# RWKV mixer: the first of a layer's four triangular substitutions moved from GpSimd to VectorE

## The edit

In each layer the substitution of head pair 0 runs on VectorE, directly behind `begin(0)`, with the same shapes and the same order of operations. GpSimd runs those of head pairs 1 to 3. The counts of two semaphores go from four to three a layer.

```diff
-                   rw_logs=8, ..., rw_w=4, rw_inv=4, ...
+                   rw_logs=8, ..., rw_w=3, rw_inv=3, ...
@@ GpSimd
                 def substitution(n):
 
-                    gp.wait_ge(S["rw_w"], told("rw_w", l, n + 1))
+                    gp.wait_ge(S["rw_w"], told("rw_w", l, n))
...
                 off_blocks(0)
                 for n in range(4):
-                    substitution(n)
+                    if n:
+                        substitution(n)
                     if n < 3:
                         off_blocks(n + 1)
                     own_blocks(n)
@@ VectorE
                 def begin(n):
 
-                    dve.transpose(W.rearrange("p j a i -> p j (a i)"), Cc).then_inc(*tells("rw_w"))
+                    dve.transpose(W.rearrange("p j a i -> p j (a i)"), Cc).then_inc(*(tells("rw_w") if n else step()))
+
+                def substitution():
+
+                    dve.wait_ge(*last())
+                    flat = W.rearrange("p j a i -> p (j a i)")
+                    for a in range(2):
+                        dve.memset(flat[:, 16 * a:512:33], 1.0).then_inc(*step())
+                    dve.wait_ge(*last())
+                    for i in range(1, 15):
+                        more = 15 - i
+                        t = term[:, 0:2 * more * i].rearrange("p (j a k) -> p j a k", j=more, a=2)
+                        tt(t, W[:, i + 1:16, :, i:i + 1].to_broadcast([128, more, 2, i]),
+                           W[:, i, :, 0:i].unsqueeze(1).to_broadcast([128, more, 2, i]), mult).then_inc(*step())
+                        dve.wait_ge(*last())
+                        tt(W[:, i + 1:16, :, 0:i], W[:, i + 1:16, :, 0:i], t, add).then_inc(*step())
+                        dve.wait_ge(*last())
 
                 def inverses(n):
 
-                    dve.wait_ge(S["rw_inv"], told("rw_inv", l, n + 1))
+                    if n:
+                        dve.wait_ge(S["rw_inv"], told("rw_inv", l, n))
...
                 grams(0)
                 begin(0)
+                substitution()
                 for g in (2, 3):
                     logs(g)
                     keys(g)
```

More of the change, by code:

```diff
@@ L341, in step_kernel @@
                    gla_z=14, gla_osq=4, gla_rstd=4, rw_lora=1, rw_kksq=4, rw_kkr=4,
-                   rw_logs=8, rw_exps=8, rw_terms=8, rw_empty=1, rw_cc=4, rw_off=4, rw_w=4, rw_inv=4, rw_zt=4, rw_zc=4, rw_zn=4, rw_h=8, rw_q=8, rw_bonus=4,
+                   rw_logs=8, rw_exps=8, rw_terms=8, rw_empty=1, rw_cc=4, rw_off=4, rw_w=3, rw_inv=3, rw_zt=4, rw_zc=4, rw_zn=4, rw_h=8, rw_q=8, rw_bonus=4,
                    rw_ysq=4, rw_yr=4, shifted=15, branch_merged=16)
```

## What the kernel has to compute

```python
def rwkv7_scan(r, decay, k, v, a_vec, b_vec, s0):
    def step(s, inp):
        rt, wt, kt, vt, at, bt = inp
        sa = jnp.einsum('bhij,bhj->bhi', s, at)
        s = s * wt[:, :, None, :] + sa[..., None] * bt[:, :, None, :] + vt[..., None] * kt[:, :, None, :]
        return s, jnp.einsum('bhij,bhj->bhi', s, rt)
    ...
```

## Where the time went without the edit

| | |
|---|---|
| median of 3 runs | 2135.07 us (2134.82 to 2139.51) |
| profiled execution, its own time | 2129.12 us |
| span of its profile | 2127.0 us |
| TensorE (PE) busy | 1960.8 us, 92% |
| VectorE (DVE) busy | 1015.1 us, 48% |
| ScalarE (ACT) busy | 820.4 us, 39% |
| GpSimd (POOL) busy | 147.1 us, 7% |
| chain that ended last | PE 77%, DVE 9%, ACT 9%, issue 2%, DMA 1%, POOL 0% |

### Profiler output for the unedited kernel

How to read it: one execution, slowest core, us unless ns; L and a number is a source line. 1 busy time by engine, 2 the same in 40 slices (tenths; PEclk the granted TensorE clock), 3 DMA queues, 4 the chain that set the end, 5 groups by cost and what they waited for, 6 DMA issues and landing times.

```text
span 2127.0 us, 37889 instructions
## 1 busy us (share of the span) xinstructions
PE 1960.8 (92%) x16403; PEld 1602.0 (75%) x16403; DVE 1015.1 (48%) x1755; ACT 820.4 (39%) x1308; POOL 147.1 (7%) x325
## 2 busy tenths in 40 slices
PE   6899899987999898999989999999699999899998
PEld 3799445645776598999979975456377769899998
DVE  0326435866753354434333444187767446443432
ACT  2533545343433335333234344253434344533321
POOL 2000000005220000000000000000322100000000
PEclk9999999998999999999999999999889999999999
DMA  6543324310212333443443432333010024344342
GB/s 227 180 121 109 105 77 132 104 60 2 87 56 81 133 120 99 119 132 101 124 134 102 129 104 82 126 122 100 25 42 23 3 69 135 100 119 136 104 123 84
DMA packets 267932, 214.42 MB, mean 101 GB/s; under 512 B 7225, under 2 KB 259544, under 8 KB 267512
## 3 DMA queue, kind: packets, MB, share of 16 engines
q1 hardware_dynamic: 264816, 204.41, 31.6%
q0 software_dynamic: 2736, 7.54, 1.1%
q10 hardware_dynamic: 216, 0.06, 0.0%
HBM read 209.10 MB, written 2.88 MB: 100 GB/s over the span
## 4 chain that ended last, share of the span: by engine, by line
PE 77%; DVE 9%; ACT 9%; issue 2%; DMA 1%; PEldq 1%; PEld 0%; ACTq 0%; POOL 0%; DVEq 0%; SPq 0%; POOLq 0%
PE bank L555 11%; PE bank L557 11%; PE bank L556 11%; PE bank L611 8%; PE bank L606 7%; PE bank L975 5%; PE bank L1159 3%; PE bank L1161 3%; PE bank L1160 3%; PE bank L617 2%; PE bank L515 2%; PE bank L814 2%; ACT h L1341 1%; PE bank L915 1%; DVE scr_rounded L1774 1%
## 5 line engine op out<-in xcount | busy, mean ns | idle before, releaser
L557 PE MATMUL bank<-scr_rounded 128*128 128x384 f32 (+1 forms) x1312 | 443.1, 338 | 0.0
L555 PE MATMUL bank<-scr_rounded 128*128 128x384 f32 x672 | 231.5, 344 | 37.3 <-DVE scr_rounded L1779 35.6
L557 PEld LDWEIGHTS bank<-scr_rounded 128*128 128x128 f32 (+1 forms) x1312 | 248.8, 190 | 1.0
L611 PE MATMUL bank<-h,ring 128*128 128x384 f32 x640 | 232.1, 506 | 15.1 <-ACT gtmp L1324 9.4
L556 PE MATMUL bank<-scr_rounded 128*128 128x384 f32 x672 | 229.7, 342 | 0.0
L1774 DVE TENSOR_TENSOR scr_rounded<-ring,scr_rounded 128x2048 fp32r<-128x2048 f32 (+1 forms) x64 | 136.1, 2126 | 189.3 <-ACT scr_rounded L1332 188.5
L555 PE MATMUL bank<-scr_rounded,gate_rounded 128*128 128x384 f32 (+1 forms) x640 | 214.0, 334 | 4.4 <-DVE scr_rounded L1774 4.4
L556 PE MATMUL bank<-scr_rounded,gate_rounded 128*128 128x384 f32 (+1 forms) x640 | 213.8, 334 | 0.0
L611 PEld LDWEIGHTS bank<-h,ring 128*128 128x128 f32 x640 | 117.6, 193 | 97.3 <-issue 27.6
L606 PE MATMUL bank<-ring,scond 128*2 128x256 f32 x768 | 176.0, 382 | 9.4 <-DVEq L350 5.0
L1774 DVE TENSOR_TENSOR scr_rounded<-ring,gate_rounded 128x2048 fp32r<-128x2048 f32 (+3 forms) x64 | 130.2, 2034 | 104.9 <-ACT gate_rounded L1332 104.3
(11 more groups left out here) (381 smaller groups left out, 3340.8 us busy)
## 6 DMA issues: line engine op xcount, KB each, us to landing
ring<-in_w_in_dram SPq DMA_DIRECT2D x56, 1024.0 KB, 5.2
ring<-in_w_ada_dram SPq DMA_DIRECT2D x48, 1024.0 KB, 5.2
ring<-in_w_ffn_in_dram SPq DMA_DIRECT2D x88, 512.0 KB, 5.1
ring<-in_w_ffn_out_dram SPq DMA_DIRECT2D x32, 704.0 KB, 4.4
ring<-in_w_out_dram SPq DMA_DIRECT2D x8, 1024.0 KB, 5.0
ring<-in_w_po_a_dram SPq DMA_DIRECT2D x4, 1024.0 KB, 6.3
ring<-in_w_po_b_dram SPq DMA_DIRECT2D x4, 1024.0 KB, 5.5
ring<-in_w_po_c_dram SPq DMA_DIRECT2D x4, 1024.0 KB, 5.0
```

Of the source, the lines that this page charges most:

```text
L555: pe.matmul(o, w_hi[:, k, :], right[0][k], start=k == 0, stop=False)
L557: ins = pe.matmul(o, w_lo[:, k, :], right[0][k], start=False, stop=k == nk - 1)
L611: ins = pe.matmul(b[:, 0:T], w[:, k, 128 * (j % 2):128 * (j % 2) + 128], h[:, k, :], start=k == 0, stop=k == KD - 1)
```

## Timing with the edit

Run time went up by 0.67%.

| | before | after |
|---|---|---|
| median of 4 runs each | 2134.95 us | 2149.03 us (2147.54 to 2150.4) |
| ratio | | 1.0067, 95% interval 1.0053 to 1.008 |
| profiled execution, its own time | 2129.12 us | 2150.40 us |
| span of its profile | 2127.0 us | 2148.6 us |
| PE busy (16403 matmuls in both) | 1960.8 us | 1971.6 us |

The change makes the kernel 0.67% slower, 14.1 us by the medians. The two profiled executions stand further apart than that, 21.6 us by their spans: the profiled one of before is 5.1 us faster than the fastest of its four runs (2134.26 us), and that of after is the slowest of its own. So the parts are measured inside a stage, and the total is taken from the medians.

A forecast was written before the change was run, and what follows sets the result against it. The prediction took VectorE to set the pace where the change acts: about 8.2 us added less 1.9 us back, +6.3 us a layer, +12.6 us over two layers on 2134.95 us, hence 2148 us, range 2141 to 2155.

The forecast's parts named there:

- The path: From the first transpose into W, VectorE sets the pace through groups 2 and 3; TensorE waits 7.8 us for its masking.
- the sign: Whole kernel: slower, chance 0.88, against 0.10 for within 0.3% and 0.02 for faster.
- the part of the clock: TensorE, idle for longer, may add some tenths of a us at a lower clock.
- The cost of the substitution: On VectorE per layer, 28 dependent operations and two memsets: 5.3 + 2.3 + 0.3 + 0.3 us, about 8.2 us.
- the 0.3 us for strided operands: Allowance for strided operands of the substitution on VectorE, 0.3 us of its about 8.2 us a layer.
- What comes back from GpSimd's silence: VectorE's groups 2 and 3 without GpSimd's traffic: 1.4 and 1.0 us, part left to GpSimd's masking; 1.9 us back.
- Net per layer: On VectorE's path, added substitution less returned contention: +6.3 us a layer.
- Both layers alike: Each layer loses the same 6.3 us, +12.6 us in all, with nothing downstream to absorb it.
- The strongest way to end not slower: Substitution only 5.7 us, all 2.7 us of contention back: 3.0 us a layer, 2141.1 us; within 0.3% had chance 0.10.

## Afterwards

### Why the prediction was right

The prediction was 2148 us (range 2141 to 2155), slower with a chance of 0.88. Measured are 2149.03 us, ratio 1.0067 (1.0053 to 1.008). The path and the sign held; the sizes of two steps and the part of the clock were off, and that the total came within about 1 us is in part luck: the two layers were counted 0.8 us too dear, and 2.3 us came in outside them, where "some tenths" had been allowed.

**Main cause.** Between the transpose into `W` (the blocks of head pair 0 to be inverted) and the masking of TensorE's factors VectorE computes the decay, key and factor terms of groups 2 and 3, back to back but for waits of up to 0.72 us for ScalarE, and TensorE waits for it. This stretch is called the stage below. The moved substitution is 28 dependent operations and two memsets in just that place. It adds 8.49 us there and gives 2.59 us back, so 5.90 us a layer and 11.8 us in the kernel, of 14.1 us measured. With the substitution on no engine the stage took 16.71 us, in the changed kernel 24.47 us, in the kernel before 18.57 us. The substitution was off the path before: GpSimd was done at 495.35 us, and VectorE took its result up at 512.60 us, without a wait.

**That it is the place, not the work,** was forecast by naming the path, and is now shown: the same 30 instructions on VectorE, moved behind the stage into the gap in which VectorE waits for TensorE's gram matrices of the next head pair, gave 2133.55 us against 2132.45 us for the kernel before (ratio 1.0005, 0.9992 to 1.0018).

**The cost of the substitution** was put at 8.2 us and measured 8.49 us. The step rested on 0.16 us for an operation of 5 elements, 1.05 ns for each further element and 0.03 us between dependent ones. The trace has 0.19 us for 28 elements and 0.28 us for 112, with 0.02 to 0.04 us between. Without the delay of the first product (0.43 us, below) the 28 operations took 7.8 us, where the terms without the 0.3 us for strided operands make 7.6 us, so that allowance was hardly used; instead the first product took 0.63 us, beside GpSimd's masking of the off blocks, against 0.20 us in the kernel where no such masking ran beside it. The Trainium skill, "VectorE: DVE Perf Modes", section "The TRN2 errata — SBUF-src ops pay a fixed extra latency per instruction", gives (N + 151) / 0.96 ns for an fp32 `tensor_tensor` addition of N elements, measured at 512 and 2048. Carried down to this case that is an estimate of 0.186 us for 28 elements and 0.274 us for 112, and this trace agrees (0.19 and 0.28 us).

**What comes back from GpSimd's silence** was counted as 1.9 us a layer: 1.4 us in group 2, an estimated 1.0 us in group 3, less 0.5 us that GpSimd's masking of the off blocks would take from the new operations instead. Right in sign and place, under-sized by a few tenths. 2.59 us came back, 1.47 us in group 2, 1.08 us in group 3 and 0.04 us behind it, and the new operations lost 0.43 us, which stands in their 8.49 us; together that is 2.16 us against the 1.9. Of the 2.59 us, 1.86 us are the effect of GpSimd's substitution on groups 2 and 3; it is the same with and without the substitution on VectorE (18.57 - 16.71 and 26.33 - 24.47 us, the latter with GpSimd kept at work on unused memory). The other 0.73 us are the scan at the head of group 2, 1.69 us before and 0.96 us after. The forecast put them to GpSimd's masking, and the runs bear it out: with the substitution on no engine the scan still overlapped that masking and still took 1.69 us. No run left the masking out. The Trainium skill, "SBUF — State Buffer", section "Who interferes with whom", says that a VectorE instruction with two SBUF inputs contends with a GpSimd instruction that reads SBUF, and that one with at most one SBUF input does not, outside its two-port modes. The trace agrees: the product held up to 0.63 us ended at 479.57 us, with GpSimd's operation ending at 479.52 us; the two memsets in the middle of that operation took 0.10 us, as they did with GpSimd idle; and the `tensor_scalar` of a group, with one SBUF tensor, took 0.48 us with GpSimd beside it and without.

**Net per layer** 6.3 us were forecast, 5.90 us measured. "Both layers alike" holds: the stage grew from 18.57 to 24.47 us in each.

**The strongest way to end not slower** was that the elements hide behind the fixed cost (5.7 us for the substitution) and all the contention comes back. It fell on the first half: 112 elements took 0.28 us and 28 took 0.19 us. Its sum had a slip: it took 2.7 us for the contention, where its own terms, 1.4 and 1.0 us, make 2.4 us; with these it gives 2141.7 us, just over the 0.3% that it was to stay within.

**The clock** was given "some tenths". In the stage and behind it TensorE's granted clock was at its lower level, 1.2 GHz, for longer: from 484 to 504 us before, from 486 to 513 us after (mean granted clock 0.50 in both stretches), with the wait for ScalarE at 12.2 us instead of 5.2 in it. The same four matmuls of the gate took 1.89 us before and 2.55 us after, rows of the two TensorE timelines:

```profile
503.73 1.89 PE L611 MATMUL bank<-h,ring 128*128 128x384 f32 x4
```

```profile
511.03 2.55 PE L611 MATMUL bank<-h,ring 128*128 128x384 f32 x4
```

That is 0.66 us in the first layer, and 2.53 against 2.25 us, 0.28 us, in the second. A second trace of the kernel before has 2.10 and 2.17 us, so by it the sum of the two layers is 0.81 instead of 0.94 us. With them 12.6 to 12.7 of the 14.1 us are accounted for, which lies inside the interval of the ratio (11.3 to 17.1 us). That the longer wait is what lengthened the slow stretch is argued, not shown: with the substitution on no engine TensorE's waits in the stage were the same in both layers (4.4 and 6.7 us), and these four matmuls took 2.90 us in one and 1.56 us in the other:

```profile
502.43 2.90 PE L611 MATMUL bank<-h,ring 128*128 128x384 f32 x4
...
1551.85 1.56 PE L611 MATMUL bank<-h,ring 128*128 128x384 f32 x4
```

**What stays open.** In the profiled execution after the change, TensorE ran at the lower clock in further places behind the stage, such as the merges of head pair 2, where 24 matmuls took 1.54 us and the same 24 had taken 0.91 us before:

```profile
619.63 1.54 PE L975 MATMUL bank<-arena,scr 64*64 64x64 f32 x24 [2.83 <-DVE scr L2130]
```

```profile
608.47 0.91 PE L975 MATMUL bank<-arena,scr 64*64 64x64 f32 x24 [2.84 <-DVE scr L2112]
```

From the first merges (514.78 us before, 522.74 us after) to the last of those of head pair 2 (618.79 and 632.72 us) the changed kernel's trace fell back a further 6.0 us, most of what the two profiled executions stand apart beyond the medians. But the kernel before loses there too: its second trace fell back 3.2 us against its first over the same work. Such stretches differ between executions, layers and kernels: the one at the first merges is missing in the first layer of one trace of the kernel before and there in the other, and it is missing in the kernel with GpSimd at work beside, whose stage is longer still. All four executions after the change had a mean granted clock of 0.965 or 0.966, below each of the 35 executions of the kernel before in the later session (0.968 to 0.974). Part of that is the longer slow stretch of the stage, in which TensorE mostly waits; whether the rest makes up the last 1.4 to 1.5 us of the median, or whether those are noise, these runs do not tell.

### What to carry to other kernels

Work moved to a faster engine is worth its new duration on that engine's path at that very point, less what it had slowed there: compare the time when its result was ready with the time when it was taken up, and if the slack is large (17 us here), having it sooner gains nothing; all that the move can gain is what the other engine's silence gives back (1.86 us a layer here). If it must move, put it where the receiving engine waits for another; here the same instructions cost 14.1 us at the front of the stage, and in such a gap 1.1 us, which does not stand clear of zero. And when an engine falls silent, price its effect on the neighbour's two-input operations operation by operation, by who ran beside whom, not by the whole stretch.

### What the runs showed of the hardware

The chain of 28 dependent small operations and two memsets took 7.9 us on VectorE with GpSimd idle. GpSimd took 17.3 us for the same in the kernel before, beside VectorE's groups 2 and 3 (478.07 to 495.35 us), and 11.9 us for head pair 1 (517.87 to 529.75 us), while VectorE mostly waited for TensorE. So both engines were slower beside each other: GpSimd 5.4 us over the substitution, VectorE 1.86 us over the two groups. The first product of head pair 0 and of head pair 1, rows of GpSimd's timeline before:

```profile
478.18 0.83 POOL L1254 TENSOR_TENSOR lora<-cst 128x28 f32<-128x28 f32 x1
...
517.98 0.28 POOL L1254 TENSOR_TENSOR lora<-cst 128x28 f32<-128x28 f32 x1
```

The contention does not go away when the order changes, it moves: with VectorE's substitution behind the stage, GpSimd's masking of the second head pair's off blocks took 2.17 us instead of 1.47 us, and the operation of VectorE beside it 1.64 us instead of 0.56 us.

The stage time repeats to 0.04 us across layers and executions, while whole executions of one kernel spread over 9 us. In that spread the clock goes along: the fastest of 25 (2129.6 us) had a mean granted clock of 0.974, the slowest (2138.49 us) 0.968. So a difference of 2 us a layer is read from the stage long before it is read from the total.
